# The second output block of cross-attention in two passes over the inner dimension, with the second expert's weights asked for by halves

**Profile.** One profiled execution on the slowest core, in us unless ns is written; L12 is line 12 of the kernel. 1 busy time (PEld: TensorE's weight loads), 2 busy tenths in 40 slices (PEclk: granted clock), 3 DMA queues, 4 the chain that ended last, 5 costly groups with the idle time before them and its releaser, 6 DMA issues. The chain is left out here.

```text
span 1448.1 us, 16850 instructions
## 1 busy us (share of the span) xinstructions
PE 1319.3 (91%) x6352; PEld 886.0 (61%) x6352; DVE 543.7 (38%) x1062; ACT 426.0 (29%) x835; POOL 388.6 (27%) x368
## 2 busy tenths in 40 slices
PE   7999999999999899987777887767999999999899
PEld 6777778888768533332222332327888887887566
DVE  3678855540333511111111111128310414674662
ACT  5343365643412000000000000026222224444741
POOL 7653222746410112221111111000445440000320
PEclk9999999999999999999999999989999999999999
DMA  7441131443406999999999999973322322231101
GB/s 241 118 146 59 58 117 58 175 144 115 176 5 235 368 417 419 422 423 419 422 425 421 423 423 422 423 305 126 117 88 94 110 87 88 88 107 40 59 23 37
DMA packets 74797, 305.62 MB, mean 211 GB/s; under 512 B 10540, under 2 KB 10716, under 8 KB 53608
## 3 DMA queue, kind: packets, MB, share of 16 engines
q1 hardware_dynamic: 68088, 293.23, 52.2%
q0 software_dynamic: 6640, 11.45, 2.5%
HBM read 295.20 MB, written 14.68 MB: 214 GB/s over the span
## 5 line engine op out<-in xcount | busy, mean ns | idle before, releaser
L795 POOL TENSOR_TENSOR ring_rounded<-ring,ring_rounded 128x512 fp32r<-128x512 f32 x192 | 253.4, 1357 | 333.2 <-ACT ring_rounded L1572 333.2
L916 PE MATMUL bank<-HT_rounded,ring_rounded 128*128 128x512 f32 (+1 forms) x576 | 220.9, 384 | 3.3 <-DVE ring_rounded L2548 2.3
L917 PE MATMUL bank<-ring_rounded 128*128 128x512 f32 (+1 forms) x576 | 218.7, 380 | 0.0
L918 PE MATMUL bank<-HT_rounded,ring_rounded 128*128 128x512 f32 (+1 forms) x576 | 218.4, 379 | 0.0
L1265 PE MATMUL bank<-ring,B 128*64 128x512 f32 x704 | 160.7, 602 | 27.1 <-DMA ring<-in_w 26.2
L918 PE MATMUL bank<-ring_rounded 128*128 128x512 f32 x352 | 137.3, 390 | 0.0
L1572 ACT ACTIVATE ring_rounded<-ring 128x2048 fp32r<-128x2048 f32 x54 | 102.8, 1914 | 109.6 <-DMA ring<-in_w_in_a 46.7
L2430 DVE TENSOR_TENSOR B<-bank,small 128x512 f32<-128x512 f32 x32 | 22.1, 692 | 284.3 <-PE bank L1255 284.3
L916 PEld LDWEIGHTS bank<-HT_rounded,ring_rounded 128*128 128x128 f32 x576 | 109.1, 189 | 29.5 <-issue 4.6
L1265 PEld LDWEIGHTS bank<-ring,B 128*64 128x64 f32 x704 | 49.2, 137 | 121.7 <-issue 86.2
L918 PEld LDWEIGHTS bank<-HT_rounded,ring_rounded 128*128 128x128 f32 x576 | 109.1, 189 | 20.5
(11 more groups left out here) (404 smaller groups left out, 2023.0 us busy)
## 6 DMA issues: line engine op xcount, KB each, us to landing
ring<-in_w SPq DMA_DIRECT2D x88, 1024.0 KB, 30.6
A<-in_w SPq DMA_DIRECT2D x20, 2048.0 KB, 32.8
ring<-in_w SPq DMA_DIRECT2D x11, 2048.0 KB, 33.3
HT<-in_w SPq DMA_DIRECT2D x20, 1024.0 KB, 31.7
XN<-in_w SPq DMA_DIRECT2D x20, 1024.0 KB, 30.0
ring<-in_w_in_a SPq DMA_DIRECT2D x16, 1024.0 KB, 5.1
ring<-in_w_in SPq DMA_DIRECT2D x14, 1024.0 KB, 7.4
ring<-in_w_in_b SPq DMA_DIRECT2D x8, 1024.0 KB, 5.6
```

The lines of the kernel that those rows point to most:

```text
L795: last = pool.tensor_tensor(r32(lo), lo, r32_read(quarter(g, True)[:, k, :]), ALU.subtract)
L916: pe.matmul(o, r32(a_hi), r32(b_hi), start=first, stop=False)
L917: pe.matmul(o, r32(a_hi), r32(b_lo), start=False, stop=False)
L918: return pe.matmul(o, r32(a_lo), r32(b_hi), start=False, stop=last)
```

**Timings so far.**

- median of 3 runs (lowest to highest): 1452.11 us (1448.28 to 1453.58)
- profiled execution, its own time: 1449.95 us
- its span: 1448.1 us
- TensorE busy: 1319.3 us (91%)
- VectorE, ScalarE, GpSimd busy: 543.7, 426.0, 388.6 us
- HBM read, over the span: 295.20 MB, 214 GB/s with what is written
- mean granted TensorE clock: 0.985 of full speed

**Computes.**

```python
def cross_attention(h, mem_n, wq, wk, wv, wo):
    ...
    o = jnp.einsum('bhqk,bkhd->bqhd', p.astype(v.dtype), v).reshape(bsz, seq, D_MODEL)
    return o @ wo

def first_block(x, mem, ...):
    ...
    x = x + cross_attention(rms_norm(x, norm_x_g[l]), rms_norm(mem, norm_mem_g[l]), w_xq[l], w_xk[l], w_xv[l], w_xo[l])
    x = x + hierarchical_moe(rms_norm(x, norm_ffn_g[l]), w_router_group[l], b_router_group[l],
                             w_router_expert[l], b_router_expert[l], w1[l], w3[l], w2[l])

def hierarchical_moe(h, w_rg, b_rg, w_re, b_re, w1, w3, w2):
    g_prob = jax.nn.softmax((xt @ w_rg).astype(f32) + b_rg.astype(f32), axis=-1)
    ...
    def run_block(args):
        x_blk, e = args
        return (jax.nn.silu(x_blk @ w1[e]) * (x_blk @ w3[e])) @ w2[e]
```

**Modification.** Tiles of `xw1` get their banks all at once. The first half of the inner dimension (four blocks of 128) is done for all four row tiles; then the second half is done tile by tile, at the places where whole tiles were done. When the first halves are done, the first two of expert 1's five transfers (1 MB each, of 6 MB in all) are issued; the other three are issued when the block is done, as all five were. One bank is passed over ahead of `route(1)`.

```diff
@@ first_plan
         opened.remove(what)
     at = opened.index(("y_t", 4))
     opened[at:at] = early
+    for t in range(1, NT):
+        opened.remove(("xw", 1, t))
+    at = opened.index(("xw", 1, 0)) + 1
+    opened[at:at] = [("xw", 1, t) for t in range(1, NT)]
+    opened.insert(opened.index(("route", 1)), ("skip", 2 * NT))
     opened.remove(("route", 3))
@@ list of weight chunks
-            add_chunk(f"xw{n}", w_nat(a["w_xo"][0], 512 * n), U, ("xw", n, 3), n == 0)
+            add_chunk(f"xw{n}", w_nat(a["w_xo"][0], 512 * n), U, ("xw", n, 3))
@@ SyncE
             for t in range(NT):
                 store_x(t, 0)
+            pieces = list(expert_pieces(1, 1))
+            wait_half_read(sp, 2 * chunk_no["xw1"])
+            for dst, src, loaded in pieces[:2]:
+                sp.dma_start(dst, src).then_inc(loaded, 16)
             for t in range(NT - 1):
                 store_x(t, 1)
             wait_half_read(sp, 2 * chunk_no["xw1"] + 1)
-            for dst, src, loaded in expert_pieces(1, 1):
+            for dst, src, loaded in pieces[2:]:
                 sp.dma_start(dst, src).then_inc(loaded, 16)
@@ TensorE
             w = chunk("xw1")
 
+            outs = [fill(U, "xw", 1, t)[:, :] for t in range(NT)]
+
+            def rows_half(t, h):
+
+                for k in range(4 * h, 4 * h + 4):
+                    last = passes(outs[t], lambda k: (yT[:, k, P * t:P * t + P], lowT[:, k, P * t:P * t + P]), w, k,
+                                  k == 0, k == KD - 1)
+                return last
+
             def second_half(t):
-                split_gemm(fill(U, "xw", 1, t)[:, :],
-                           lambda k: (yT[:, k, P * t:P * t + P], lowT[:, k, P * t:P * t + P]), w)
-
+                rows_half(t, 1).then_inc(bank_filled, 1)
+
+            for t in range(NT):
+                last = rows_half(t, 0)
+            last.then_inc(first_half_read, 1)
             second_half(0)
             turn_x2(0, 0)
             turn_x2(1, 0)
@@
             turn_x2(3, 0)
             route(0)
+            done[0] += 1
             route(1)
             second_half(3)
```

**Forecast.** Bound in turn by the chain from cross-attention's last row tile to the first gather, then the expert-weight stream on full DMA engines; 1.3 us later, up to 1 us back, about +0.8: 1453 us, 1448.5 to 1457 in 8 of 10 cases.

**Outcome.** About level: a run takes 0.29% more time than it did.

| | before | after |
|---|---|---|
| median (22 runs each, lowest to highest) | 1451.59 us (1446.75 to 1455.79) | 1455.41 us (1452.01 to 1459.21) |
| span of the profiled execution | 1448.1 us | 1452.3 us |
| mean granted TensorE clock, profiled execution | 0.985 | 0.986 |

The ratio of after to before is 1.0029, with a 95% interval of 1.0020 to 1.0038: the change makes the kernel slower, by about 4 us (0.0029 x 1451.59 = 4.2; the medians lie 3.8 apart, the spans of the two profiled executions 4.2).

What follows compares the result with a forecast made beforehand.

Steps and rivals of the forecast that it cites:

- The early 2 MB bring nothing: Expert 1's early transfers: their 5 us don't count, since the next weights, issued at 493.88, wait for the first gathered tokens.
- VectorE falls behind when half tiles follow one another, and TensorE waits for the third tile's add: Ahead of the first route: VectorE adds the third tile at 461.2; TensorE arrives at about 460.3 and waits until 461.9.
- The two routes and the last half tile then end near 468.1, 1.3 us later: End of the block on TensorE: near 468.1 instead of 466.8 us; routing, gather and the whole stream follow.
- A gather on emptier queues may give up to 1 us back: First gather of tokens: emptier DMA queues may return up to 1 us of the 1.3 us delay.
- The whole stream follows: Stream of expert weights: it moves later along with routing and gather, after the block's 1.3 us delay.
- The other side that the prediction named: Early weights empty the queues for gather and stores; 5 us come back whole, ending near 1448 us; no separate chance given.

**Why the prediction was right in its range and wrong in its sum.**

The main cause of the measured 4 us is TensorE's idle wait of 1.28 us ahead of the first route, together with a fall of TensorE's granted clock to half (0.50) behind it, which costs 3.20 us more in the traced execution. With the banks handed out so that the wait goes, and all else of the change kept, the kernel took 0.9994 times the time before (0.9981 to 1.0007); the old kernel with nothing but a wait of 1.57 us at this place took 1.0029 times the time before, as the changed kernel did. With the wait kept but filled with idle products the kernel took 1.0006 times (0.9993 to 1.0019), though the first route came no sooner; so the length of the wait is not all that is lost. That the wait brings the loss is thus shown by the runs; that it brings the fall is not, as is said below.

- *The early 2 MB bring nothing.* Right: with all five transfers put back to the end of the block the kernel still took 1.0023 times the time before (1.0011 to 1.0035), and in both traces the next weights waited for the first gathered tokens. The reason that the prediction read from its rows, DMA engines half idle just before the next weights, was misread: the stretch from 490 to 495 us holds the gather itself. In the 5 us ahead of it the engines were full before (share 1.04); the early request emptied them (0.23), and the gather was no faster for it.
- *VectorE falls behind when half tiles follow one another, and TensorE waits for the third tile's add.* Right, and in its size: the third add was forecast for 461.2 and began at 461.41; the wait was forecast at 1.6 us and was 1.28.
- *The two routes and the last half tile then end near 468.1, 1.3 us later.* This is the step that failed. It took all of this work at full clock. The routes and the last half tile ran largely at a granted clock of 0.50 (464.2 to 471.0 us), and the last tile was added at 471.99 instead of 466.96. Of these 5.03 us, 1.28 are the wait and 3.20 the clock (8.04 us from the second route to the last add, against 4.84 in an execution where the clock held); 0.37 lay ahead of the block already (the add just before it came at 439.20 instead of 438.83), and 0.18 are left.
- *A gather on emptier queues may give up to 1 us back.* No row stood behind this term, and it gave none: from the first gather's start to the issue that waits for it there are 3.36 us in both traces (490.52 to 493.88, 494.94 to 498.30). Still 0.6 us came back on the way, close to what the sum had allowed; that is luck, as it came from elsewhere. Before, the clock had fallen at about 487.2 us, and the second half of the routing table's products took 2.15 us; after, it stood at 1.00 there, and they took 1.23. So 5.03 us at the last add were 4.42 at the next weights.
- *The whole stream follows.* Right: 4.42 us at its start, 4.28 behind its end, 4.2 in the spans.

The forecast of +0.8 us thus lacked one term of 3.2 us. The change stayed within 0.5%, and the range (1448.5 to 1457) held 1455.41 by its width, over ten times the forecast change, and not because the sum was right. The other side that the prediction named, 5 us given back by the early weights, did not come.

The Trainium skill, in "TensorE: Matmul & The Clock Gate", section "A second HAM failure mode: psum-queue depth-cycling", tells of a kernel in which frequent short idle times of TensorE between groups of matmuls, as it cycled through PSUM banks, made the clock swing between its two levels and so cost throughput. The trace of the changed kernel agrees in kind, with a single wait: 1.28 us for a PSUM bank, and 0.50 about 2 us behind its end. The falls without a wait that the other traces show are not of this kind.

One thing stays open: what decides whether the clock falls here in a given execution, and for how long. It fell in both traced executions of the kernel without the wait, for about half as long and at a cost of 1.57 us in the first, and in one of the two traced executions of the kernel with the wait filled. Idle waits of 1.44 to 1.46 us stand in all eight traces further on, ahead of the routing table's first products, and none was followed by a fall within 10 us; so a wait of this length does not bring one by itself. That the kernel without the wait shows no loss in its runs fits its traces nearly: counted from the last add ahead of the block, the next weights left 0.99 and 0.85 us later than before in its two traced executions (56.04 and 55.90 us, before 55.05), in the changed kernel 4.05 (59.10), and its interval reaches up to 1.0 us. The mean clocks of the runs don't settle it: 0.989 or more stands in two of 22 runs with the wait, in six of twelve with it filled, in three of twelve without it, and in only two of 29 of the kernel before, which has no such wait. Of the kernel before one execution was traced, one of its shorter ones (1449.95 us); whether its clock falls at the routes in longer ones is not known.

**What to carry to other kernels.**

Price a new wait of TensorE by its length and by the work that stands behind it, and ask whether that work could run at half clock; in the changed kernel's trace a wait of 1.3 us and the half clock behind it cost 4.5. When tiles are made shorter between uses of another engine, lay that engine's time per tile (3.4 us here) against the new spacing (3.6 us), and count how far it starts behind: the first tile took VectorE 5.3 us. Where banks are handed out in turn, see whose bank a small product gets; passing over two banks removed the wait at no cost that the runs show. Before calling the queues idle ahead of a transfer, see whether the stretch that is read holds the transfer itself.

**What the runs showed of the hardware that was not expected.**

- The granted clock fell behind idle waits of 1.25 to 1.57 us in each of the three traced executions that had one ahead of the routes, to 0.50, 2 to 4 us after the wait's end. It fell in three of the four traced executions of the two-pass order without one, too, at the end of the 32 thin products (36 columns each) of the routes and with TensorE busy all the time. The fall's length does not go with the wait: it lasted about 6.8 us in the changed kernel (464.2 to 471.0) and in one execution with the wait filled (464.8 to 471.6), and half as long without the wait (464.6 to 468.0) as well as in the old kernel with the wait put in (464.0 to 467.4), where it cost 1.57 and 1.58 us.
- What a fall costs hangs on the work behind it. The kernel before had one at 487.2 to 493.8 us, in the routing tables; the changed kernel had it at 464.2 to 471.0, in the routes and the last half tile, and none at the tables. One doesn't replace the other as a rule: the old kernel with the wait, and one execution with the wait filled, had both. From the last add to the next weights there are 26.68 to 26.92 us in the three traces with a fall at the tables and 26.20 to 26.41 in the five without, so that fall costs some 0.5 us, against 3.20 for one of like length at the routes. Mean clocks of 0.985 and 0.986 over the span hide this difference.
